# Hybrid decoder block on one core: recurrent exponents in split float32r over four levels, gate columns early, and an expert gather in plain float32 with sixteen weight pieces ahead

**Trace summary.** How to read it: one execution, slowest core, us unless ns; L and a number is a source line. 1 busy time by engine, 2 the same in 40 slices (tenths; PEclk the granted TensorE clock), 3 DMA queues, 4 the chain that set the end, 5 groups by cost and what they waited for, 6 DMA issues and landing times.

```text
span 1594.4 us, 18120 instructions
## 1 busy us (share of the span) xinstructions
PE 1472.2 (92%) x7112; PEld 890.7 (56%) x7112; DVE 531.3 (33%) x794; ACT 379.2 (24%) x594; POOL 45.2 (3%) x62
## 2 busy tenths in 40 slices
PE   6999999987889987999999999999999999999986
PEld 5788888776768865435345335335335335335332
DVE  4754444366577565021221121121121121121113
ACT  5544344234454342101101001001001001001003
POOL 2000000120010020000000000000000000000000
PEclk8999999999989998999999999999999999999998
DMA  8555655512102247999999999999999999999996
GB/s 282 185 185 195 201 185 194 179 36 71 53 6 102 73 149 305 360 415 422 421 420 422 422 422 422 422 422 421 423 422 422 422 422 422 422 422 422 422 416 256
DMA packets 101562, 489.60 MB, mean 307 GB/s; under 512 B 8416, under 2 KB 12720, under 8 KB 52608
## 3 DMA queue, kind: packets, MB, share of 16 engines
q1 hardware_dynamic: 100272, 484.68, 76.5%
q0 software_dynamic: 944, 4.07, 0.9%
q10 hardware_dynamic: 288, 0.07, 0.0%
HBM read 486.70 MB, written 2.10 MB: 307 GB/s over the span
## 4 chain that ended last, share of the span: by engine, by line
PE 75%; DMA 13%; DVE 7%; ACT 2%; issue 2%; POOL 0%; SPq 0%; POOLq 0%; ACTq 0%; DVEq 0%
PE bank L1167 20%; PE bank L1223 13%; DMA ring<-in_moe_w_up 12%; PE bank L1146 8%; PE bank L740 7%; PE bank L742 7%; PE bank L741 7%; PE bank L1205 2%; PE bank L1046 1%; PE bank L929 1%; PE bank L1019 1%; PE bank L1242 1%; PE bank L899 1%; PE bank L1179 1%; DVE scr L2037 1%
## 5 line engine op out<-in xcount | busy, mean ns | idle before, releaser
L1167 PE MATMUL bank<-ring,xg 128*64 128x512 f32 x2032 | 458.5, 594 | 11.8 <-DMA ring<-in_moe_w_up 10.3
L1167 PEld LDWEIGHTS bank<-ring,xg 128*64 128x64 f32 x2032 | 153.7, 137 | 292.1 <-issue 259.0
L1223 PE MATMUL bank<-ring,scr 128*64 128x512 f32 x960 | 222.4, 615 | 15.0 <-ACT scr L1549 15.0
L740 PE MATMUL bank<-w_hi,x_hi 128*128 128x512 f32 x416 | 163.3, 393 | 8.0 <-DVE w_lo L304 8.0
L304 DVE TENSOR_TENSOR w_lo<-ring,w_hi 128x2048 fp32r<-128x2048 f32 x52 | 118.8, 2291 | 137.4 <-ACT w_hi L298 137.4
L741 PE MATMUL bank<-w_hi,x_lo 128*128 128x512 f32 x416 | 162.9, 392 | 0.0
L742 PE MATMUL bank<-w_lo,x_hi 128*128 128x512 f32 x416 | 162.8, 391 | 0.0
L1223 PEld LDWEIGHTS bank<-ring,scr 128*64 128x64 f32 x960 | 75.0, 141 | 136.4 <-issue 131.0
L298 ACT ACTIVATE w_hi<-ring 128x2048 fp32r<-128x2048 f32 x52 | 99.2, 1914 | 145.2 <-PE bank L742 139.7
L2055 DVE TENSOR_TENSOR proj<-proj,bank 128x512 f32<-128x512 f32 x120 | 73.1, 681 | 179.1 <-PE bank L1205 179.1
L2030 DVE TENSOR_SCALAR xg<-bank,gain 128x256 f32<-128x256 f32 x64 | 31.0, 484 | 231.4 <-PE bank L1146 231.4
(11 more groups left out here) (294 smaller groups left out, 1428.6 us busy)
## 6 DMA issues: line engine op xcount, KB each, us to landing
ring<-in_moe_w_up SPq DMA_DIRECT2D x128, 1024.0 KB, 18.4
ring<-in_moe_w_down SPq DMA_DIRECT2D x128, 1024.0 KB, 17.3
ring<-in_moe_w_gate SPq DMA_DIRECT2D x126, 1024.0 KB, 17.4
ring<-in_w_in SPq DMA_DIRECT2D x52, 1024.0 KB, 4.9
ring<-in_w_out SPq DMA_DIRECT2D x16, 1024.0 KB, 5.6
scr<-in_x SPq DMA_DIRECT2D x2, 1024.0 KB, 6.4
ring<-in_cmp_w_k SPq DMA_DIRECT2D x2, 1024.0 KB, 5.4
ring<-in_cmp_w_v SPq DMA_DIRECT2D x2, 1024.0 KB, 5.2
```

The lines of the kernel that those rows point to most:

```text
L740: pe.matmul(acc, xh, w_hi, start=start, stop=False)
L1167: last = pe.matmul(bank[w][64 * u:64 * u + 64, :], xg[:, c, (2 * i + u) * SLOTS:(2 * i + u + 1) * SLOTS], expert_slot(k, pair)[:, cc * NCH ...
L1223: last = pe.matmul(bank[2 + n][64 * u:64 * u + 64, :], hT[:, c, 64 * u:64 * u + 64], expert_slot(k, pair)[:, n * NCH:(n + 1) * NCH], start ...
```

**Old kernel.**

| what | before |
| --- | --- |
| median of three runs | 1599.54 us |
| profiled execution, its own time | 1596.43 us |
| its span | 1594.4 us, 18120 instructions |
| PE busy | 1472.2 us (92%) |
| DVE, ACT, POOL busy | 531.3, 379.2, 45.2 us |
| DMA | 489.60 MB, mean 307 GB/s |
| expert products, L1167 | 458.5 us busy, x2032 |
| gather L1146, rounded half and rest | 102.7 and 98.8 us busy, x256 each |

**Task.**

```python
def reference(x, ...):
    h = rmsnorm(x, attn_norm)
    proj = h @ w_in                       # 2048 x 6704
    y_hg = hgrn2_mixer(hq, hf, hi, hg, lower_bounds, hg_out_norm)
    y_nsa = rmsnorm(nsa_mixer(nq, kc, vc, ksl, vsl, kwn, vwn, gr, ...), nsa_out_norm)
    x = x + concat(y_hg, y_nsa) @ w_out   # 2048 x 2048
    x = x + hier_moe(rmsnorm(x, ffn_norm), ...)
    return rmsnorm(x, final_norm)

def hgrn2_mixer(q, f_raw, i, g, lb, out_gain):
    f = lb + (1.0 - lb) * sigmoid(f_raw)
    log_f, k = log(f), 1.0 - f
    # per chunk and head:
    bcum = cumsum(log_f)
    scores[t, s] = sum_k q[t, k] * exp(bcum[t, k] - bcum[s, k]) * k[s, k]      # s <= t
    o = scores @ v + (q * exp(bcum)) @ state
    return rmsnorm(o, out_gain) * silu(g)

def hier_moe(x, ...):
    # top-1 of 4 groups, then top-2 of its 8 experts for every token
    hid = silu(xb @ w_gate[e]) * (xb @ w_up[e])       # 2048 x 512 each
    return (hid @ w_down[e]) * w                      # 512 x 2048
```

**Modification.** The exponents take four levels at once: the log gates are split into a rounded part and a rest, and two float32r products of 512 columns against four masks side by side give four levels of one head; one bank holds one head. Four decay buffers let ScalarE run three levels ahead. The two cross terms are read from the same products. The gate columns are projected inside the input projection, their sigmoid and the silu are taken there, and the first attention scores and the side jobs use other banks. The start waits for each token tile alone, and the constants come by SyncE's queue. The rests of the second half of the attention output go from GpSimd to VectorE and have buffers of their own, and router products stand between the pieces of the output projection. The gather reads the residual itself in float32, and the rounding of the residual is gone; sums go to another buffer from the first pair on. Four instead of two pieces have buffers of their own, two of which are loaded before the second half of the output projection. The diff, cut to its core:

```diff
-GATE_CH = IN_CH
-ORDER = [2, 3, 0, 1, 4, 5, 10, 11, 12, 8, 9, 6, 7, GATE_CH]
+ORDER = [2, 3, 0, 1, 4, 5, 6, 7, 10, 11, 12, 8, 9]
...
+FOUR = 4 * 128
+UPTO, AFTER = FOUR, (NL + 1) * 128
...
+        banks = ctx.enter_context(nc.psum_tensor("bank", [P, 8 * 512], F32))
+        bank = [banks[:, 512 * n:512 * n + 512] for n in range(8)]
...
+        LFH, LFL = (over(name, xt_at + 4 * T * HG * n, T * HG).rearrange("p (t c) -> p t c", t=T)
+                    for n, name in enumerate(("lf_hi", "lf_lo")))
+        assert (cst_at + 4 * C_M) % 32 == 0
+        masks = over("masks", cst_at + 4 * C_M, (NL + 2) * 128)
...
+        Y2H, Y2L = (over(name, at, 8 * SEQ).rearrange("p (c t) -> p c t", c=8)
+                    for name, at in (("y2_hi", y_at), ("y2_lo", scr_at)))
+        Y_PARTS = [(YH, YL), (Y2H, Y2L)]
...
-        def split_y_pool(pool, half):
+                act.activation(Y_PARTS[half][0][:, c, t], XT[:, 8 * half + c.start:8 * half + c.stop, t], ACT.Copy).then_inc(xh_ready, 1)
+
+        def rest_of_y(eng, half):
+            hi, lo = Y_PARTS[half]
             for n in range(4):
-                pool.wait_ge(xh_ready, 8 + 4 * half + n + 1)
+                eng.wait_ge(xh_ready, 8 + 4 * half + n + 1)
                 c, t = y_block(n)
-                pool.tensor_tensor(YL[:, c, t], XT[:, 8 * half + c.start:8 * half + c.stop, t],
-                                   YH[:, c, t].bitcast(F32), ALU.subtract).then_inc(xl_ready, 1)
+                eng.tensor_tensor(lo[:, c, t], XT[:, 8 * half + c.start:8 * half + c.stop, t],
+                                  hi[:, c, t].bitcast(F32), ALU.subtract).then_inc(xl_ready, 1)
...
-        decay = [scr[:, 2048 + 512 * n:2560 + 512 * n] for n in range(2)]
-        pair = [scr[:, 3072 + 512 * n:3584 + 512 * n] for n in range(2)]
+        decay = [scr[:, 512 * n:512 * n + 512] for n in range(4)]
+        pair = [scr[:, 2048 + 512 * n:2560 + 512 * n] for n in range(4)]
+        pair_k, pair_q = pair[2], pair[3]
...
+        ITEMS = [("level", n) for n in range(NL)] + [("after", 0)] + [("level", NL + n) for n in range(NL)] + [("upto", 0)]
+        PAIRS_OF_HALF = sum(2 if kind == "level" else 1 for kind, _ in ITEMS)
...
+        ACC = proj[:, T * D:2 * T * D].rearrange("p (t c) -> p t c", t=T)
...
-        XSH = over("xs_hi", proj_at + 4 * T * D, T * D).rearrange("p (t c) -> p t c", t=T)
-        XSL = over("xs_lo", xt_at, T * D).rearrange("p (t c) -> p t c", t=T)
...
-        ahead = [nc.alloc_sbuf_tensor_at(f"ahead{u}", [P, PIECE], F32, offset=ahead_at + 4 * PIECE * u)[:, :]
-                 for u in range(2)]
+        ahead = [nc.alloc_sbuf_tensor_at(f"ahead{u}", [P, PIECE], F32, offset=at)[:, :]
+                 for u, at in enumerate((xt_at, xt_at + 4 * PIECE, ahead_at, ahead_at + 4 * PIECE))]
+        AHEAD_PIECES = len(ahead)
...
+            sp.dma_start(cst[:, 0:128], consts[:, 0:128]).then_inc(ident_loaded, 16)
+            sp.dma_start(gain[:, 0:KC], attn_norm[0].rearrange("(p c) -> p c", p=P)).then_inc(ident_loaded, 16)
             for tau in range(T):
-                sp.dma_start(XN[:, tau, :], x_v[:, tau, :]).then_inc(x_loaded, 16)
+                sp.dma_start(XN[:, tau, :], x_v[:, tau, :]).then_inc(x_loaded[tau], 16)
...
+            def first_pair_piece(k):
+
+                w, j = (gate_v, up_v)[k // 2 % 2], k // 4
+                sp.dma_start(ahead[k - EP], w[k % 2, :, j * PIECE:(j + 1) * PIECE]).then_inc(ahead_loaded[k - EP], 16)
+
             def pair_loads(e, pair, by_columns=False):
 
                 for k in range(PAIR_PIECES):
                     if isinstance(pair, int) and pair == 0 and k < EP:
+                        if k == 0:
+                            sp.wait_ge(xl_ready, 8)
+                            first_pair_piece(EP)
+                            first_pair_piece(EP + 1)
                         if k < FRONT_SLOTS:
                             sp.wait_ge(piece_used, MOE_PIECE - FRONT_SLOTS + k + 1)
                         elif k == FRONT_SLOTS:
                             sp.wait_ge(out_saved, 2 * OUT_CH)
                     elif is_ahead(k, pair):
-                        sp.wait_ge(rstd_ready, 1)
-                    elif isinstance(pair, int) and pair == 1 and k < 2:
+                        if k >= EP + 2:
+                            sp.wait_ge(rstd_ready, 1)
+                            first_pair_piece(k)
+                        continue
+                    elif isinstance(pair, int) and pair == 1 and k < AHEAD_PIECES:
...
+                if q == 0:
+                    for tau in range(T):
+                        pe.wait_ge(x_rest[tau], i + 1)
...
+                    if (q, i) == (1, PP - 1):
+                        gate_columns()
+                    elif (q, i) == (2, 1):
+                        turn_gates()
+
+
+            def exponents(hg, group):
+
+                tau, part = divmod(group, 2)
+                if hg or group:
+                    pe.wait_ge(decay_ready, hg * len(ITEMS) + 4 * group)
+                m = 0 if part == 0 else UPTO if tau else AFTER + 128 - FOUR
+                for j in range(4):
+                    h = slice((4 * hg + j) * 128, (4 * hg + j + 1) * 128)
+                    pe.matmul(bank[j][:, :], LFH[:, tau, h], masks[:, m:m + FOUR], start=True, stop=False)
+                    last = pe.matmul(bank[j][:, :], LFL[:, tau, h], masks[:, m:m + FOUR], start=False, stop=True)
+                last.then_inc(expo_done, 1)
...
+            EXPONENTS_AFTER = {0: 1, 4: 2, 8: 3}
...
-                def exponents(n):
-                    kind, tau, lv = STEPS[n]
-                    g = hg * len(STEPS) + n
-                    if kind == "diag":
-                        return
-                    b = bank[4 + n % 2]
-                    if kind == "level":
-                        if n >= 2:
-                            pe.wait_ge(decay_ready, decays_upto(hg, n - 2))
-                        for j in range(4):
-                            h = 4 * hg + j
-                            last = pe.matmul(b[:, j * 128:(j + 1) * 128], LF[:, tau, h * 128:(h + 1) * 128],
-                                             cst[:, C_M + lv * 128:C_M + lv * 128 + 128], start=True, stop=True)
-                        last.then_inc(expo_done, 1)
-                    else:
-                        pe.wait_ge(decay_ready, decays_upto(hg, n - 1))
-                        for u in range(2):
-                            for j in range(4):
-                                h = 4 * hg + j
-                                m = C_M + (NL + u) * 128
-                                last = pe.matmul(bank[4 + u][:, j * 128:(j + 1) * 128],
-                                                 LF[:, 1 - u, h * 128:(h + 1) * 128],
-                                                 cst[:, m:m + 128], start=True, stop=True)
-                            last.then_inc(expo_done, 1)
...
-                exponents(0)
                 for n in range(len(STEPS)):
-                    if n + 1 < len(STEPS):
-                        exponents(n + 1)
                     products(n)
+                    if n in EXPONENTS_AFTER:
+                        exponents(hg, EXPONENTS_AFTER[n])
                     between(place)
                     place += 1
+                if not hg:
+                    exponents(1, 0)
+                    pe.wait_ge(hid_ready, 2)
...
-            for what, q, i in TAIL[:2]:
-                project(q, i)
-            pe.wait_ge(pc_ready, 1)
-            for tau in range(T):
-                for o in range(2):
-                    last = pe.transpose(bank[5][:, (2 * tau + o) * 128:(2 * tau + o + 1) * 128],
-                                        sc[:, tau, 8 * o:8 * o + 8, :].rearrange("p h n -> p (h n)"), ident)
-            last.then_inc(pcT_done, 1)
-            for what, q, i in TAIL[2:]:
-                project(q, i)
-            turn_gates()
...
+            scores(0)
+            scores(1)
+            pe.wait_ge(pc_ready, 1)
...
+                    if ch and i == 0:
+                        turn_x2(ch - 1)
+                    elif ch:
+                        if ch == 1:
+                            pe.wait_ge(route_loaded, 64)
+                            pe.wait_ge(out0_saved, len(OUT0))
+                        route(ch - 1)
...
-            def gather_one(c, tau, half, banks):
-                return pe.matmul(banks[c % 4][:, 0:QUAD * SLOTS], half[:, tau, c:c + 127 * KC + 1:KC], disp[:, tau, :],
-                                 start=tau == 0 and half is XSH, stop=tau == T - 1 and half is XSL)
+            def gather_one(c, tau, banks):
+                return pe.matmul(banks[c % 4][:, 0:QUAD * SLOTS], X2[:, tau, c:c + 127 * KC + 1:KC], disp[:, tau, :],
+                                 start=tau == 0, stop=tau == T - 1)
...
-                    pe.wait_ge(xs_hi_ready, 2 * OUT_CH)
-                    pe.wait_ge(xs_lo_ready, 2 * OUT_CH)
...
+                    for tau in range(T):
```

(81 more changed lines are left out.)

391 lines of the change are left out of this document (192 added, 199 removed).

**Effect.** The edit saved 0.9% of the run time.

The changed kernel takes 1583.6 us, the median of four runs (1582.48 to 1584.77), beside 1598.26 us for the kernel before in the same rounds. The ratio is 0.991, with a 95% interval of 0.9898 to 0.9922. It is faster by 14.7 us, where 42 us were forecast.

What follows compares the result with a forecast made beforehand. From 670 us on the expert weights were taken to bound the kernel, so only time won earlier counts. Terms 18 + 6 + 4 + 9 + 5 = 42 us gave 1558 us, range 1541 to 1576.

Steps and rivals of the forecast that it cites:

- the gate columns: Stretch of 55 us after the recurrence: the gate columns and their wait go into the projection, 6 us.
- the recurrence: Largest term: cheaper exponents take 20 us off TensorE, decays three levels ahead save some waits; term 18 us.
- the way to the router: Before the router: the wait for the rests on GpSimd and the rounding of the residual go, 9 us together.
- the start: Kernel start: a small gain load no longer comes first and the first products wait for less, 4 us.
- The exponents before: Recurrence: 224 level exponents cost 30.5 us, 0.136 us each; with 32 cross exponents at that price, 35 us.
- The new ones: Recurrence: 64 float32r products replace the old exponents, at an estimated 0.24 us 15 us.
- stretch of 55 us: Stretch after the recurrence, from which the gate columns and their wait were to go, giving 6 us.
- the wait for the rests: Before the router: the wait on GpSimd, 4.54 us and what follows, goes; part of the 9 us term.
- The gather and the two added pieces: First quad, 632 to 670 us: gather saves 8 us of TensorE, stream uses 5; pieces fill idle DMA time.
- The strongest danger named: Expert stage: a float32 gather product over 0.6 us makes TensorE bound every quad; 0.02 for slower.
- The end near 1602 us: Outcome of that danger: eight quads at 5 us more give back all 42 us.

**Why the prediction was wrong in size.**

The direction was right and the size was not: 42 us were forecast, 14.7 us measured (1583.6 us, ratio 0.991, 0.9898 to 0.9922). By the landmarks of the two profiled executions, in which 14.0 us are gained, 28 us of the forecast are missing: 12 at the gate columns and the stretch that they left, 7 in the recurrence, 6 at the gather, 2 on the way to the router and 1 at the start.

**The main cause of the gain is the exponents.** With them put back to plain float32, one level at a time, and all else as changed, the kernel took 1593.13 us; that is 10.7 of the 14.7 us, with an uncertainty of 2.5, and 9.2 of the 15.1 us by the start of the gather. They gain because TensorE has less to do: its busy time in the recurrence fell from 93.4 to 82.6 us, and the recurrence from 115.5 to 104.3 us. The buffers that let ScalarE run ahead gave under 2 us by themselves. The second part is the way to the second half of the output projection, 6 us shorter. TensorE waited 7.87 us there for the rests of the attention output, and 0.87 us in the changed kernel. With the rests back on GpSimd alone it waited 2.45 us and the kernel took 1586.38 us, 4.0 us more by the ratios with an uncertainty of 3.3; so the larger part of the wait went with the earlier turning of that output and the separate buffers. Those two, the new start and the new place of the router products were not put back one by one; their shares are read from the landmarks alone.

**The recurrence, forecast 18 us, gave 11.** The prediction read it from 330 to 437 us; by the timeline it ran from 308.9 to 424.4 us, 115.5 us with TensorE busy for 93.4. Its window left out the first 21 us and took in the first 13 us of what follows. In the sum two prices were off. The exponents before were priced at 0.136 us each, busy time over count. In the timeline eight of them start every 0.89 us, so 256 take 28 us and not 35. The kernel before:

```profile
318.28 1.06 PE L899 MATMUL bank<-cst,scr 128*128 128x128 f32 x8
319.17 1.06 PE L929 MATMUL bank<-scr 128*128 128x128 f32 x8
```

The new ones were priced at 15 us, at an estimated 0.24 us each for which no row stood. At full clock a batch of eight takes 1.95 us, so that price held there; but three of the eight batches met a low clock and took 2.54 to 3.48 us, and all eight take 18.9 us. Of the kernel after, the first instruction of two batches and what follows each:

```profile
315.47 0.48 PE L907 MATMUL bank<-masks,lf_hi 128*128 128x512 f32 x1
...
317.42 1.05 PE L955 MATMUL bank<-scr 128*128 128x128 f32 x8
...
333.42 0.80 PE L907 MATMUL bank<-masks,lf_hi 128*128 128x512 f32 x1 [1.44 <-ACT scr L1453]
...
336.90 1.95 PE L955 MATMUL bank<-scr 128*128 128x128 f32 x16
```

And no wait went away with the decays running ahead: TensorE stood idle for 22 us before and after. Leaving out half of the new exponent products took 5.7 us off TensorE and 3.6 us off the stretch, so less work there still pays, at a discount.

**The gate columns, forecast to give 6 us, cost instead.** The step that failed took the time of the gate columns, and the wait beside them, as time that would go when they moved. They had filled a time in which TensorE waited for VectorE, and the wait stayed. Moved into the projection, where TensorE is full, they take 3.6 us, and two of the 3.3 us won at the start are gone by the projection's end. The place that they left got 4 us longer, 40.3 instead of 36.3 us. (The prediction's stretch of 55 us, 437 to 492 us, was another one: the first output product starts at 460.67 us in the kernel before, so over half of it is output projection.) Two events cut the stretch in three parts: TensorE's transposes of the compressed attention's weights, which wait for VectorE's softmax, and the turning of the recurrence's output, which waits for VectorE's gating. All times are in us, and the clock is the granted clock of the second part.

| kernel | stretch | to the transposes | to the turning | to the first output product | clock |
| --- | --- | --- | --- | --- | --- |
| before | 36.3 | 11.2 | 13.0 | 12.1 | 0.87 |
| changed | 40.3 | 13.6 | 14.2 | 12.4 | 0.62 |
| changed, two reductions put back behind the softmax | 40.2 | 11.5 | 13.0 | 15.8 | 0.71 |
| changed, unread products in the wait | 37.2 | 13.6 | 11.7 | 11.9 | 0.92 |

The largest part, 2.4 of the 4 us, stands ahead of the transposes and is an order of work. In the changed kernel two reductions over the first attention scores (L1841) stand in VectorE's queue ahead of the softmax, whose first step after them is L1850. Then come the transposes and, behind them, the products of the compressed output. VectorE and TensorE of the kernel after:

```profile
419.20 0.88 DVE L1841 TENSOR_REDUCE nmx<-bank 128x2 f32<-128x256 f32 x2
...
420.62 1.42 DVE L1841 TENSOR_REDUCE nmx<-bank 128x2 f32<-128x512 f32 x2 [0.35 <-PE bank L1002]
...
422.15 0.88 DVE L1850 TENSOR_TENSOR scr<-scr,cst 128x256 f32<-128x256 f32 x2
```

```profile
425.65 1.12 PE L1011 MATMUL bank<-cst,scr 128*128 128x128 f32 x4 [5.06 <-DVE scr L1856]
...
427.55 6.06 PE L1020 MATMUL bank<-scr 128*128 128x512 f32 x8 [0.78 <-DVE scr L1862]
```

The same two of the kernel before:

```profile
435.57 0.66 PE L970 MATMUL bank<-cst,scr 128*128 128x128 f32 x4 [3.96 <-DVE scr L1808]
...
437.01 5.48 PE L981 MATMUL bank<-scr 128*128 128x512 f32 x8 [0.40 <-DVE scr L1814]
```

With the two reductions put back the first two parts are those of the kernel before again. The time of the kernel stayed, 1583.38 us, since the exponentials that need them then stood ahead of ScalarE's roundings, and the first output product waited 2.87 us for GpSimd behind them.

The granted clock of TensorE, whose two levels are 1.2 and 2.4 GHz, makes the smaller part. Over the whole stretch it fell from 0.86 to 0.70. The second and third part grew by 1.2 and 0.4 us: the transposes took 1.12 instead of 0.66 us, the eight instructions of the compressed output 6.06 instead of 5.48 us. With 3.66 us of work that nobody reads put into the wait, the eight took 3.96 us, the second part lost 2.6 us and the stretch 3.1. That is more than the clock had cost against the kernel before, where the eight had met a low clock too. In the kernel with float32 exponents the third part took 9.9 us at a clock of 0.84, where it took 12.4 us at 0.62 in the changed kernel. "TensorE: Matmul & The Clock Gate" of the Trainium skill, section "HAM oscillation — how this bites in real kernels", says that waits between groups of matrix products throttle the clock, so that the next group starts slow. The trace agrees: the eight instructions after the wait took 6.06 us, and 3.96 us with the filler ahead of them.

**The start and the way to the router were sized about right:** 3.3 us against 4, and 6.7 us against 9. The size of the second owes something to luck: the forecast had the wait for the rests go because they left GpSimd, but that move took 1.6 us off the wait, and 5.4 us went with the earlier turning and the separate buffers.

**The gather and the two added pieces, forecast 5 us, gave nothing.** With only the gather, the rounding, the place of the sums and the pieces put back the kernel took 1583.63 us, the same. The step that failed took 0.136 us for the price of a float32 product of 128 columns, where it was the price of one of its two instructions, and so expected four float32 gather products to take half of the 1.99 us of eight float32r ones. Every float32 product stands in the trace as two instructions: 256 programmed gather products count 512, as the 256 pairs of float32r did, and eight instructions take 2.08 us against 1.99. The counts of the kernel before showed it, with 224 instructions for 112 level exponents. "FP8 and Floating Point Precision" of the Trainium skill, section "TensorE Precision Notes", says that true float32 takes four passes through the array. By that rule the hoped-for halving of the gather could not come. The trace agrees: a score product of 256 float32 columns takes 0.43 us at full clock, in two instructions, where a float32r one of 512 columns takes 0.23 us. So the first quad (the first four experts) was paced by TensorE as before, and pieces that were loaded earlier only made the DMA wait longer: the DMA share from the gather's start on is 0.81 against 0.93, and the seventeenth piece waits for the same product.

**What held:** the expert stage is bound by the weights, the later quads keep their 119.3 us, from one wait for weights in the chain to the next (1036.03 to 1155.29 us, and 930.53 to 1049.82 us before), and of the 15.1 us by which the gather starts earlier 14.0 arrive at the end. The strongest danger named, a float32 gather product over 0.6 us, did not come: it takes 0.48 us in the later quads, and over 0.6 us only in the first sixteen instructions, whose granted clock was low. The end near 1602 us that was named for it does not follow from its own terms: eight quads at 5 us, or all 42 us given back, end at 1598 to 1600 us.

**What to carry to other kernels.**

Price an instruction by the distance between the starts of a full run of them in the timeline, and count programmed products against the trace's count before a price is carried from one data type to another. Work that stands in an engine's wait costs nothing there; moving it to a full stretch costs its whole length, and on TensorE the emptied wait can cost a second time by the clock. When a stretch gets longer, compare it event by event before the clock is blamed: here the order of VectorE's work made 2.4 of the 4 us. Before buffers are added ahead of a stream, find the product that frees the next buffer: if that doesn't move, more pieces in flight only lengthen the idle time.

**What the runs showed that I had not expected.**

- Sixteen gather instructions with a strided stationary operand took 3.85 us in float32r at a granted clock of 0.51, and eight took 1.99 us at full clock: 0.24 and 0.25 us each. The same number in plain float32 took 5.46 us at 0.68, 6.21 us at 0.59 and 6.50 us at 0.56 in three kernels, and 0.26 us each at full clock in the first quad. The pair of float32r products is the better gather where the clock is low. That a float32r gather product of 256 columns takes no less than a projection product of 512 (0.23 us) points at its weight load, which is shown with 313 to 315 ns for the strided operand and 189 ns for the projection's; no run varied the stride, so this is not shown.
- Adding 3.66 us of unread work shortened a stretch of 40.3 us by 3.1 us, as its granted clock went from 0.70 to 0.82.
- The gather change on the kernel before made it 8 us slower, and on the new front part it changed nothing; about 5 us of that are a stop in TensorE's instruction stream in the last pair of experts, whose cause stays open.
